# First two token tiles of an encoder layer's input projection multiplied step by step over the channels

## The diff under test

The channels are taken in five steps of 1, 2, 2, 2 and 1 chunks. For each step the queue brings the shift and scale columns of these chunks and then the rows of `w_in` that they multiply, all 1744 columns of them. Tiles 0 and 1 are normed and transposed first and stored to `uT` without modulation. Each step's columns are then formed in bank 7, VectorE modulates both tiles in `uT` in place, and TensorE adds this step's products of both tiles, whose sums stay open in banks 0 to 6; the two groups of 208 columns share bank 5, opened by a product of zeros. The homes of the `w_ada` columns, the order of the evacuations of tiles 0 and 1, and the place of tile 2's norm, square root and transposes change with it. Tiles 2 to 7 are worked on as before. The loads of x for tiles 2 to 7 still follow on the SyncE queue.

```diff
+STEPS = ((0, 1), (1, 3), (3, 5), (5, 7), (7, 8))
...
-        self.w_ada_sb = self.uT[:].rearrange("p k t -> p (k t)").rearrange("p (j k n) -> p j k n", j=2, k=KD)
-        w = [self.w_ada_sb[:, 0], self.w_ada_sb[:, 1],
-             self.lat_in[:, 0:KD * 512].rearrange("p (k n) -> p k n", k=KD), self.hm[:]]
+        homes = (mod[:, 0:2, :].rearrange("p a d -> p (a d)"), self.lat_in[:], self.hm[:].rearrange("p t n -> p (t n)"),
+                 self.vaug[:].rearrange("p t h e -> p (t h e)"), mod[:, 2:4, :].rearrange("p a d -> p (a d)"))
+        w = [home[:, 0:KD * 2 * (k1 - k0) * P].rearrange("p (k j n) -> p k j n", k=KD, j=2) for home, (k0, k1) in zip(homes, STEPS)]
         ca, wt = self.ca, self.wt
         cols = [(0, 512), (512, 512), (1024, 400), (1424, 320)]
+        first_cols = [(0, 512), (512, 512), (1024, 512), (1536, 208)]
+        CKV2 = first_cols[2][1] - 16 - QL
+        first_at = [[(2, 0), (3, 0), (4, 0), (5, 0)], [(0, 0), (1, 0), (6, 0), (5, 208)]]
         with ExitStack() as x, nc.Block() as block:
             cc = self.sb("c_cols", [P, KD], ctx=x)
             brow = self.sb("b_ada_rows", [32, P], ctx=x)
             part = mod[:, 4, :].rearrange("p (j n) -> p j n", j=2)
             modc = self.sb("mod_cols", [P, 2, KD], ctx=x)
+            bc = self.sb("b_ada_cols", [P, 2, KD], ctx=x)
             xs = self.sb("x_tiles", [P, 2, D], ctx=x)
             xn = self.sb("x_normed_tiles", [P, 2, D], ctx=x)
             st = self.sb("st1", [P, 2, 6], ctx=x)
             mv = self.sb("mv1", [P, 2], ctx=x)
             ve = self.sb("ve1", [P, 2], ctx=x)
             one = self.sb("one1", [P, 1], ctx=x)
+            zr = self.sb("zero_row", [1, 416], ctx=x)
             ident = self.c(C_ID)
             SH, SC = 0, 1
 
             @block.sync
             def _(sp):
+                def step(i):
+                    k0, k1 = STEPS[i]
+                    for j in range(2):
+                        sp.dma_start(w[i][:, :, j, :], w_ada[:, :, j * D + k0 * P:j * D + k1 * P]).then_inc(s_w[i], 16)
+                    if i == 0:
+                        sp.dma_start(xs[:, 1], x_t[1]).then_inc(s_x[1], 16)
+                    sp.dma_start(wt[:, k0:k1, :], w_t[:, k0:k1, :]).then_inc(s_wt[i], 16)
+
                 sp.dma_start(cc[:], self.i["c"].rearrange("(p k) -> p k", k=KD)).then_inc(s_c, 16)
                 sp.dma_start(xs[:, 0], x_t[0]).then_inc(s_x[0], 16)
-                for n in range(EARLY):
-                    sp.dma_start(w[n], w_ada[:, :, n * 512:n * 512 + 512]).then_inc(s_w[n], 16)
-                sp.dma_start(wt[:, :, 0:512], w_t[:, :, 0:512]).then_inc(s_wt[0], 16)
-                sp.dma_start(xs[:, 1], x_t[1]).then_inc(s_x[1], 16)
-                for g, (c0, m) in list(enumerate(cols))[1:]:
-                    sp.dma_start(wt[:, :, c0:c0 + m], w_t[:, :, c0:c0 + m]).then_inc(s_wt[g], 16)
+                for i in range(len(STEPS)):
+                    step(i)
                 for t in range(2, TT):
                     sp.wait_ge(s_xn, t - 1)
                     sp.dma_start(xs[:, t % 2], x_t[t]).then_inc(s_x[t % 2], 16)
                 w_q = self.i["w_in"].rearrange("(k p) n -> p k n", p=P)
+                sp.wait_ge(s_mm, len(STEPS))
                 for j in range(2):
                     sp.dma_start(self.w_qk[:, j], w_q[:, :, j * P:(j + 1) * P]).then_inc(self.s_wqk[j], 16)
 
             @block.gpsimd
             def _(pool):
+                nc.gpsimd.memset(zr[:], 0.0).then_inc(s_zr, 1)
+                pool.wait_ge(s_mm, len(STEPS))
                 nc.gpsimd.memset(self.vaug[:, :, :, HD:HD + 1], 1.0).then_inc(s_one, 1)
 
...
+                def turned(t):
+
+                    dve.wait_ge(s_tr, t + 1)
+                    nc.vector.tensor_copy(self.uT[:, 4:KD, t * P:(t + 1) * P], ps[:, 2 * t + 1, :].rearrange("p (k t) -> p k t", k=4)).then_inc(s_ud, 1)
+
+                def first_modulated(i):
+
+                    k0, k1 = STEPS[i]
+                    dve.wait_ge(s_col, i + 1)
+                    nc.vector.tensor_tensor(modc[:, :, k0:k1], ps[:, 7, 0:2 * (k1 - k0)].rearrange("p (j k) -> p j k", j=2), bc[:, :, k0:k1], ALU.add).then_inc(s_mod, 1)
+                    dve.wait_ge(s_mod, i + 1)
+                    for k in range(k0, k1):
+                        op = nc.vector.tensor_scalar(self.uT[:, k, 0:2 * P], self.uT[:, k, 0:2 * P], modc[:, SC, k:k + 1], modc[:, SH, k:k + 1], ALU.mult, ALU.add)
+                    op.then_inc(s_um, 1)
+
...
-                def values(t):
-
-                    dve.wait_ge(s_g[0], t + 1)
-                    nc.vector.tensor_copy(self.vaug[:, t, :, 0:HD], ps[:, 2, :].rearrange("p (h d) -> p h d", h=H)).then_inc(s_e[0], 1)
-
-                def narrow(t):
-
-                    dve.wait_ge(s_g[2], t + 1)
-                    nc.vector.tensor_copy(self.gt[:, t, :], ps[:, 4, 0:16])
-                    nc.vector.tensor_copy(self.cq[:, t, :], ps[:, 4, 16:400]).then_inc(s_e[2], 1)
+                def values(t, n, bank):
+
+                    dve.wait_ge(s_g[0], n)
+                    nc.vector.tensor_copy(self.vaug[:, t, :, 0:HD], ps[:, bank, :].rearrange("p (h d) -> p h d", h=H)).then_inc(s_e[0], 1)
+
+                def narrow(t, n, bank):
+
+                    dve.wait_ge(s_g[2], n)
+                    nc.vector.tensor_copy(self.gt[:, t, :], ps[:, bank, 0:16])
+                    if t < 2:
+                        nc.vector.tensor_copy(self.ckv[:, t, 0:CKV2], ps[:, bank, 16 + QL:16 + QL + CKV2])
+                    nc.vector.tensor_copy(self.cq[:, t, :], ps[:, bank, 16:16 + QL]).then_inc(s_e[2], 1)
 
                 dve.wait_ge(s_const, 32)
                 normed(0)
                 dve.wait_ge(s_bcol, 1)
-                ch.link(nc.vector.tensor_copy(modc[:, SH, :], ps[:, 7, 0:KD]))
-                ch.link(nc.vector.tensor_scalar_add(modc[:, SC, :], ps[:, 7, KD:2 * KD], 1.0))
-                dve.wait_ge(s_col, EARLY)
-                nc.vector.tensor_tensor(modc[:].rearrange("p a k -> p (a k)"), modc[:].rearrange("p a k -> p (a k)"), ps[:, 6, 0:2 * KD], ALU.add).then_inc(s_mod, 1)
-                dve.wait_ge(s_mod, 1)
-                modulated(0)
-                for t in range(TT):
+                ch.link(nc.vector.tensor_copy(bc[:, SH, :], ps[:, 6, 0:KD]))
+                ch.link(nc.vector.tensor_scalar_add(bc[:, SC, :], ps[:, 6, KD:2 * KD], 1.0))
+                turned(0)
+                normed(1)
+                turned(1)
+                dve.wait_ge(s_ua, 2)
+                dve.wait_ge(s_ud, 2)
+                for i in range(len(STEPS)):
+                    first_modulated(i)
+                    if i == 1:
+                        normed(2)
+                values(1, 1, 0)
+                narrow(1, 1, 6)
+                modulated(2)
+                values(0, 2, 2)
+                narrow(0, 2, 4)
+                for t in range(2, TT):
                     if t + 1 < TT:
                         normed(t + 1)
-                    values(t)
+                    values(t, t + 1, 2)
                     if t + 1 < TT:
                         modulated(t + 1)
-                    narrow(t)
+                    narrow(t, t + 1, 4)
 
             @block.scalar
             def _(act):
@@ -302,15 +343,20 @@
                 act.wait_ge(s_c, 16)
                 nc.scalar.activation(ca[:], cc[:], ACT.Silu).then_inc(s_cact, 1)
 
-                def partial(n):
-                    act.wait_ge(s_mm, n + 1)
-                    if n > 1:
-                        act.wait_ge(s_col, n - 1)
-                    nc.scalar.copy(part[:, n % 2], ps[:, 2 + n % 2, :]).then_inc(s_part, 1)
+                def partial(i):
+                    n = 2 * (STEPS[i][1] - STEPS[i][0]) * P
+                    act.wait_ge(s_mm, i + 1)
+                    if i > 1:
+                        act.wait_ge(s_col, i - 1)
+                    nc.scalar.copy(part[:, i % 2, 0:n], ps[:, 7, 0:n]).then_inc(s_part, 1)
 
                 def std(t):
                     act.wait_ge(s_var, t + 1)
                     nc.scalar.activation(ve[:, 1:2], ve[:, 0:1], ACT.Sqrt).then_inc(s_std, 1)
+
+                def turned(t):
+                    act.wait_ge(s_tr, t + 1)
+                    nc.scalar.copy(self.uT[:, 0:4, t * P:(t + 1) * P], ps[:, 2 * t, :].rearrange("p (k t) -> p k t", k=4)).then_inc(s_ua, 1)
 
                 def modulated(t):
 
@@ -320,26 +366,42 @@
                                                   bias=modc[:, SH, k:k + 1], scale=modc[:, SC, k:k + 1])
                     op.then_inc(s_ua, 1)
 
-                def outputs(t):
-                    act.wait_ge(s_g[1], t + 1)
-                    nc.scalar.activation(self.hm[:, t, :], ps[:, 3, :], ACT.Sigmoid).then_inc(s_e[1], 1)
+                def outputs(t, n, bank):
+                    act.wait_ge(s_g[1], n)
+                    nc.scalar.activation(self.hm[:, t, :], ps[:, bank, :], ACT.Sigmoid).then_inc(s_e[1], 1)
 
                 def latents(t):
```

(124 more changed lines are left out.)

## What the kernel has to compute

```python
c_act = jax.nn.silu(c)
mod = c_act @ w_ada[l] + b_ada[l]
sh1, sc1, g1, sh2, sc2, g2 = jnp.split(mod, 6, axis=-1)
u = (_layernorm(x) * (1.0 + sc1[:, None, :]) + sh1[:, None, :]).astype(dt)
proj = u @ w_in
qm, km, vm, om, gates, cq, ckv, kr = jnp.split(proj, _split_points(IN_SIZES), axis=-1)
```

## The kernel as it stood

| | |
|---|---|
| median of 3 runs | 1552.65 us (1549.85 to 1554.17) |
| the profiled execution | 1552.12 us, its span 1550.3 us |
| granted TensorE clock, mean | 0.968 of full |
| busy: TensorE | 1459.2 us (94%) |
| busy: VectorE / ScalarE | 563.8 us (36%) / 362.3 us (23%) |
| L390, matmuls of this projection, x512 | 190.2 us busy, 532 ns each, 1.9 us idle before |
| TensorE busy in 0 to 12 / 12 to 24 / 24 to 36 us | 0.28 / 8.12 / 10.13 us |
| granted clock in 24 to 36 / 36 to 48 / 48 to 60 us | 0.64 / 0.88 / 1.00 |
| DMA rate in 12 to 24 / 24 to 36 / 36 to 48 / 48 to 60 us | 389 / 396 / 392 / 104 GB/s |

### Profiler output for the unedited kernel

The page is one execution under the profiler, slowest core; times in us unless marked ns, Lnnn a source line. Parts: engine busy times, 40 slices in busy tenths (PEclk is TensorE's granted clock), DMA queues, the critical chain, the costliest instruction groups (busy, mean ns, idle before and its releaser), DMA issues. The chain is left out here.

```text
span 1550.3 us, 19741 instructions
## 1 busy us (share of the span) xinstructions
PE 1459.2 (94%) x7289; PEld 811.2 (52%) x7290; DVE 563.8 (36%) x1126; ACT 362.3 (23%) x745; POOL 97.0 (6%) x96
## 2 busy tenths in 40 slices
PE   5999999997989899998999489999999999999987
PEld 2555554446868566665555354444444444444443
DVE  1121208457768533334777631111111111111118
ACT  2121213117634344443111111111111111111121
POOL 0000002000000000000000011111111111111110
PEclk8999999999989999999999679999999999999999
DMA  9301002127950200004111289959789889999975
GB/s 357 139 28 41 0 0 35 35 63 203 251 164 1 109 0 0 0 0 147 55 68 64 109 348 397 417 214 396 311 358 395 313 347 390 421 399 385 426 284 211
DMA packets 98613, 305.49 MB, mean 197 GB/s; under 512 B 18241, under 2 KB 53357, under 8 KB 89352
## 3 DMA queue, kind: packets, MB, share of 16 engines
q1 hardware_dynamic: 89880, 287.08, 48.4%
q0 software_dynamic: 8064, 16.80, 3.0%
q10 hardware_dynamic: 624, 1.03, 0.2%
HBM read 289.86 MB, written 25.76 MB: 204 GB/s over the span
## 5 line engine op out<-in xcount | busy, mean ns | idle before, releaser
L390 PE MATMUL ps<-w_in_tok,uT 128*128 128x512 f32 (+2 forms) x512 | 190.2, 532 | 1.9 <-ACT uT L319 1.9
L1807 PE MATMUL ps<-w_down_sb,hidT 128*128 x320 | 153.4, 612 | 0.0
L390 PEld LDWEIGHTS ps<-w_in_tok,uT 128*128 128x128 f32 x512 | 97.3, 191 | 89.3 <-issue 58.7
L1791 PE MATMUL ps<-w_gate_sb,x_slotsT 128*128 x320 | 142.2, 598 | 0.4 <-ACT x_slotsT L1890 0.4
L1791 PE MATMUL ps<-w_up_sb,x_slotsT 128*128 x320 | 140.6, 592 | 0.0
L1467 PE MATMUL ps<-uT,hT 128*128 128x512 f32 x256 | 114.1, 600 | 0.0
L536 PE MATMUL ps<-uT,mod 128*128 128x512 f32 x256 | 112.7, 601 | 0.8 <-PEq L204 0.8
L2044 DVE TENSOR_TENSOR hid<-silu_g,ps 128x512 f32<-128x512 f32 x20 | 13.8, 688 | 258.8 <-PE ps L1791 258.8
L1791 PEld LDWEIGHTS ps<-w_gate_sb,x_slotsT 128*128 128x128 f32 x320 | 61.4, 192 | 77.4 <-issue 77.4
L1791 PEld LDWEIGHTS ps<-w_up_sb,x_slotsT 128*128 128x128 f32 x320 | 60.8, 190 | 76.5 <-issue 76.5
L1807 PEld LDWEIGHTS ps<-w_down_sb,hidT 128*128 128x128 f32 x320 | 55.8, 189 | 65.1 <-issue 64.3
(11 more groups left out here) (390 smaller groups left out, 1835.4 us busy)
## 6 DMA issues: line engine op xcount, KB each, us to landing
light_gate_sb<-in_w_gate SPq DMA_DIRECT2D x20, 2048.0 KB
light_up_sb<-in_w_up SPq DMA_DIRECT2D x20, 2048.0 KB
light_down_sb<-in_w_down SPq DMA_DIRECT2D x20, 2048.0 KB, 15.1
w_gate_sb<-in_w_gate SPq DMA_DIRECT2D x12, 2048.0 KB
w_up_sb<-in_w_up SPq DMA_DIRECT2D x12, 2048.0 KB, 18.1
w_down_sb<-in_w_down SPq DMA_DIRECT2D x12, 2048.0 KB
mod<-in_w_ada SPq DMA_DIRECT2D x8, 1024.0 KB, 8.3
w_ada_late<-in_w_ada SPq DMA_DIRECT2D x8, 1024.0 KB, 7.8
```

The lines of the kernel that those rows point to most:

```text
L390: mm = nc.tensor.matmul(ps[:, 2 + g, 0:n], self.uT[:, k, t * P:(t + 1) * P], wt[:, k, c0:c0 + n], start=k == 0, stop=k == KD - 1)
L1791: m = m_.matmul(ps[:, bank, :], xT[:, k, :], wt[:, bass.ds(buf, 1), k, :].rearrange("p a f -> p (a f)"), start=k == 0, stop=k == KD - 1)
L1807: m = m_.matmul(ps[:, 5 + half, :], hT[:, k, :], wd[:, bass.ds(buf, 1), k, half * 512:half * 512 + 512].rearrange("p a f -> p (a f)"), sta ...
```

## Measured

Change in run time: +0.71%.

| | before | with the change |
|---|---|---|
| median | 1552.93 us (4 runs, 1549.85 to 1554.17) | 1563.2 us (4 runs, 1559.09 to 1563.45) |
| ratio to before | | 1.0071, 95% interval 1.0052 to 1.009 |
| the profiled execution, its span | 1552.12 us, 1550.3 us | 1559.09 us, 1557.2 us |
| granted TensorE clock, mean | 0.968 | 0.966 |
| tile 2's first product starts | 86.0 us | 95.04 us |

What follows compares the result with a forecast made beforehand. TensorE was taken to starve until tile 2's load at 53 us; step 2 near 58.5, plus 29.3 and about 9.5, put tile 2 near 97.5 to 98 against 86.0: 12 us more, 1564.5 us, range 1555 to 1571.

Steps and rivals of the forecast that it cites:

- Tile 2's first product started at 86.0 us before, and its new start sets the end: TensorE, this stage: full from tile 2's first product, about 86.0 us before, so its new start sets the stage's end.
- VectorE and ScalarE block on tile 2's load: Between steps 1 and 2, in-order VectorE's norm and ScalarE's square root wait for tile 2's 0.5 MB, queued behind all weights.
- TensorE runs out of work near 37 us: TensorE before step 2: early work between 13 and 37 us, worth 7 to 8 us, then waiting for tile 2's load.
- The load lands near 53 us: SyncE queue: tile 2's load lands at 49.3 us by 0.39 MB per us, plus 4 for short rows: 53.
- The term added for short rows of `w_ada`: Modulation columns in rows of 512 and 1024 bytes load slower than the full rate: 4 us added to the landing.
- The price of 6.0 us for 1 MB: Loads in rows of 1024 bytes: 1 MB took 6.0 us at best, against 2.7 at the full rate.
- From the landing, 3.2 us of norm and 2.3 us of copy, column products and modulation: Between tile 2's landing and step 2: these two terms in sequence, so step 2 starts near 58.5 us.
- The rest, 38.8 us: Step 2 to tile 2: 29.3 us for five of eight chunks, about 9.5 for sums, hand-overs, slow matmuls, transpose and banks.
- The sum, 12 us more: Whole kernel: tile 2 starts near 97.5 to 98 against 86.0, so 12 us more; slower by over 0.3% had chance 0.85.
- The way to the other side: Tile 2's load lands before 35 us, tile 2 starts near 78, kernel takes 1545; faster by over 0.3% had chance 0.09.

## Looking back

### Why the prediction was right

The main cause: TensorE ran out of work at 43.9 us and waited 9.84 us for a copy by ScalarE that stood, through VectorE, behind the load of tile 2 of x, the last in the queue. With this load moved ahead of step 2's weights the kernel took 1548.37 us instead of 1563.2, and with the load left last and only the norm of tile 2 and its square root moved two steps later it took 1548.43.

- **Tile 2's first product started at 86.0 us before, and its new start sets the end.** Right: it started at 95.04, and the six tiles behind it took 145.85 us as before. The start moved by 9.0 us and the median by 10.3; the rest of the kernel varies by 4.8 us between six profiles (1315.3 to 1320.1 us), which covers the difference but doesn't explain it.
- **VectorE and ScalarE block on tile 2's load.** Right: VectorE stood 20.89 us until it, ScalarE 26.71. That both work off their instructions in order is also what the Trainium skill says ("Perfetto Trace Analysis", Tensor Engine Instruction (MATMUL, LD_WEIGHTS)); the trace agrees, as ScalarE's copy ran at 53.15 although its partial sums were ready at about 41.
- **TensorE runs out of work near 37 us.** It was 43.9. The first product was taken to start at 13, when the data were there (they were, at 12.5: the loads up to it hold 3.0 MB, not the 3.5 that were named), and started at 19.22: tile 1's norm and transposes, the copies to `uT` and the product of zeros stood ahead of it. This makes the gap shorter, 12.8 us up to the next product of step 2 (9.84 of them idle) where the forecast had 21.5, but not the time: what sets the start behind the gap is the load.
- **The load lands near 53 us.** It was there at 51.09. The step's place in the queue was right: with it after step 3's weights it was there at 45.49. The term added for short rows of `w_ada` was mis-sized, 4 us where about 1.8 was lost against a steady 0.39 MB per us: the columns came at about 350 GB/s, the last of them at 290 to 340, and the longer rows of `w_in` at 405 to 440 gave part of it back. The price of 6.0 us for 1 MB had been read from loads that were timed from issue to landing, which includes their latency. That descriptors on each DMA engine are consumed in ring order is stated by the Trainium skill ("DMA: Bandwidth & Descriptors", Queues, rings and completion order); the traces agree, as the same load was there at 51.09 behind all the weights and at 45.49 with step 4's behind it.
- **From the landing, 3.2 us of norm and 2.3 us of copy, column products and modulation.** The sum was right by luck, 5.5 us forecast and 5.6 measured (51.09 to 56.73), as two misses cancel. The copy waited for the square root in the middle of the norm and not for the norm's end: it ran at 53.15, 2.1 us after the landing, while the norm ended at 54.3. Copy, column products and modulation then took 3.6 us, 0.9 of the excess because the column products ran at the lower clock (1.87 us and not 0.95).
- **The rest, 38.8 us.** It took 38.3 (56.73 to 95.04), with 1.4 us of it lost by the 24 product instructions at the lower clock.
- **The sum, 12 us more.** By the trace 9.0 us in the stage, by the medians 10.3. Of the 3 us in the stage 1.9 are the landing and 0.4 the remainder behind it; the rest is rounding (the terms gave 97.3, and 97.5 to 98 was written). So the mechanism was right, but that 1563.2 us came within 1.3 us of the forecast 1564.5 is in part luck: the one traced execution of the changed kernel took 1559.09, and the other three were longer by about 4 us that no term of the forecast stands for.
- **The way to the other side: with the load in time, tile 2 starts near 78 and the kernel takes 1545.** The condition didn't hold. With the load moved to make it hold, tile 2 started at 83.1 and the kernel took 1548.4. Mis-sized by the first product again: it came at 19.1 us and not at 13, 6.1 us later, and tile 2 came 5.1 us later. Little of that was in reach of a small edit: with the first step's columns brought forward as well, the first product came 2.0 us earlier and tile 2 by only 1.4 us, as the first eight product instructions then took 5.75 us instead of 5.14 at the lower clock.

So the step-wise order is worth 2.6 us (by the ratio) to 3.5 us (by the medians) once the load is out of its way, and the change gave that away and 10 us more. What stays open is why the three other executions of the changed kernel took 1563.2 to 1563.5 us when the profiled one took 1559.09. The granted clock can account for part of it, by an estimate: a mean of 0.964 instead of 0.966 over 1560 us is 6 us more at half of full speed, which costs up to 3 us. Why it was lower is not shown.

### What to carry to other kernels

When work is cut finer to start it sooner, walk through each in-order engine's program and ask of every wait where in the queue its data now stand: a load issued last, met by VectorE or ScalarE before an instruction that TensorE needs, holds up everything behind it. Place such a load by when its consumer stands in the program, or place the consumer behind the urgent work; here either edit made the kernel shorter by about 14 us (0.9%), of which 11 to 12 us were in this stage. A start that is allowed by the data is not yet a start: trace the chain of norm, transpose, copy and columns before pricing the gain.

### What the runs showed of the hardware

- With the queue kept full, `w_ada` in rows of 1024 bytes came at about 350 GB/s, in rows of 512 bytes at 290 to 340, and `w_in` in rows of 6976 bytes at 405 to 440, in alternate stretches of one execution; in the kernel before, with rows of 1280 to 2048 bytes, the rate was 377 to 410 over 12 to 50 us. That the length of the rows sets the rate is argued from this, not tested by itself.
- A gap in TensorE's work was followed by the lower of its two clock levels, 1.2 GHz (0.50 of full speed). These are the gap of the changed kernel and the two stretches behind it; the column behind the busy times is the granted clock:

```profile
core 0: us, PE busy (x) PEld busy (x) DVE busy (x) ACT busy (x) POOL busy (x), PEclk, DMA share, GB/s
43.90:53.70 9.80, 0.03 (x1) 0.00 (x0) 2.20 (x7) 0.66 (x2) 0.00 (x0) 0.61 0.72 248
53.70:60.00 6.30, 6.03 (x15) 3.69 (x16) 1.49 (x4) 0.02 (x1) 0.00 (x0) 0.53 0.27 83
60.00:73.60 13.60, 13.07 (x53) 6.28 (x51) 0.90 (x3) 0.59 (x1) 0.00 (x0) 1.00 0.00 0
```

  The clock fell inside the gap of 9.84 us (it was 0.50 from 46 us on) and cost 2.8 us behind it: 0.92 on the column products, 0.44 on the products of 208 columns, 1.42 on the 24 product instructions. With the load after step 3's weights the gap was only 2.29 us, from 45.9 to 48.2. There the clock was 1.00 throughout the gap and fell just behind it (0.74 over 48.2 to 50.3 us, 0.88 over 50.3 to 60.4), and 1.6 us were lost: the 24 product instructions took 10.18 us instead of 9.05, the products of 208 columns 0.92 instead of 0.60, the column products 1.05 instead of 0.95. The shorter gaps between steps, of 0.6 us or so, were followed by no such loss.
- The mean granted clock of an execution goes with its time, in one and the same kernel. Of 31 executions of the kernel before, the two with a mean of 0.973 took 1545.4 and 1546.2 us, and the two with 0.966 took 1553.0 and 1557.3 us. A change worth 2 or 3 us needs many executions, or the trace of its stage, to be seen beside this.
